# Latent chunks accumulated with the contraction outside, one small weight row at a time, and products of zeros ahead of the first

### What does this kernel compute?

```python
def mla_mixer(h, cos, sin, w_in, g_qa, w_q_up, g_kva, w_kv_up, g_qn, g_kn, w_o):
    B, S, _ = h.shape
    proj = h @ w_in                      # (512, 2048) @ (2048, 512 + 512 + 64 + 2048)
    c_q, c_kv, k_rope, gate = jnp.split(
        proj, [MLA_Q_LORA, MLA_Q_LORA + MLA_KV_LORA, MLA_Q_LORA + MLA_KV_LORA + MLA_ROPE], axis=-1)
    q = (rms_norm(c_q, g_qa) @ w_q_up).reshape(B, S, MLA_HEADS, MLA_QK)
    kv = (rms_norm(c_kv, g_kva) @ w_kv_up).reshape(B, S, MLA_HEADS, MLA_NOPE + MLA_V)
    k_nope, v = jnp.split(kv, [MLA_NOPE], axis=-1)
    k = jnp.concatenate([k_nope, jnp.broadcast_to(k_rope[:, :, None, :], ...)], axis=-1)
    ...
    return (o * jax.nn.silu(gate)) @ w_o
# then: x = x + mla_mixer(rms_norm(x, a_norm), ...), the shared keys and values, and the second layer
```

### Which lines change?

The loops of the first stage are exchanged. The weights of `ckv` now come as 16 rows of 128 x 576, one for each tile of the contraction; a row is multiplied into all four latent chunks (in four banks of PSUM) and into a fifth bank for the rotary columns, before the next row. In that fifth bank the low half of the 64 rotary columns stands beside the high half, so two products take the place of three; the two halves of the result are added afterwards. The input `xk` comes in loads of one tile, one tile, and then seven of two; the gains come after the first weight row. The first row has an order of its own: high by high needs only the high halves. The latents are evacuated together after the stage, and their sums of squares go behind the first two `cq` chunks. The order of the input halves, of the tables' banks and of the loads of squares is adapted. Ahead of everything TensorE does six products of zeros, 128 x 256. Four semaphores of the residual's loads become one.

```diff
@@ -84,15 +84,27 @@
-XK_UNITS, XK_CH = 8, 2
+XK_PARTS = (0, 1, 2, 4, 6, 8, 10, 12, 14, KD)
+XK_UNITS = len(XK_PARTS) - 1
+CKV_W = LORA + ROPE
 SQ_RING = 2
 SQUARES = [("xw", i) for i in range(4)] + [("xs", i) for i in range(2 * TT)]
-SQUARES_AFTER = {7: 2, 9: 2, 11: 1, 13: 1, 16: 1, 18: 1, 25: 1, 26: 1, 29: 1, 31: 1}
-SQUARED_AT_LATENT = {1: 2, 2: 4, 3: 5}
+SQUARES_AFTER = {13: 2, 17: 2, 21: 2, 26: 1, 27: 1, 31: 1, 32: 1, 35: 1, 37: 1}
+SQUARED_AT_KEY = {15: 2}
+SQUARED_AT_CQ = {1: 6}
 SQUARED_AT_GATE = {0: 8, 2: 10, 4: 12}
-XK_AFTER = {0: (0, 1, 2, 3), 1: (4, 5, 6, 7)}
+XK_AFTER = {0: 0, 1: 1, 2: 2, 4: 3, 5: 4, 6: 5, 8: 6, 10: 7, 12: 8}
 EARLY_AFTER = (12, 15, 18, 21, 24, 27)
-XQ_AFTER = {8: (0, 1), 9: (2, 3)}
+XQ_AFTER = {9: (0,), 10: (1,), 11: (2,), 13: (3,)}
+XQ_SPLIT = {10: 0, 11: 1, 12: 2, 14: 3}
+INPUTS = []
+for k in range(KD):
+    if k in XK_PARTS:
+        INPUTS.append(("xk", XK_PARTS.index(k)))
+    if k in XQ_SPLIT:
+        INPUTS.append(("xq", XQ_SPLIT[k]))
+KRX, KRU, KRD = 1, 2, 3
+WARM = 6
...
@@ -138,7 +150,7 @@
-        add("ckv", 2 * KL + 2)
+        add("ckv", KD)
...
@@ -252,7 +264,7 @@
-        sq_c, _ = place(at_cq, ("sq_c", [P, 2, S], F32))
+        sq_c, _ = place(at_x, ("sq_c", [P, KL, S], F32))
...
@@ -266,6 +278,7 @@
+        zeros, _ = place(at_sq, ("zeros", [P, 2 * P], F32))
...
@@ -363,10 +377,14 @@
-            return bank[j % KL]
+            return bank[j]
+
+        rope_bank, sums_bank, tables_bank = bank[KL], bank[5], bank[2:6]
 
         def out_bank(n):
 
+            if n < N_PH:
+                return bank[6 + n % 2]
...
@@ -513,12 +525,18 @@
-                sp.dma_start(raw(r, UW), io[name][i]).then_inc(ld[plan.slot[r]], 16)
-                for n in XK_AFTER.get(r, ()):
-                    sp.dma_start(xk_raw[:, XK_CH * n:XK_CH * n + XK_CH, :], io["xk"][n]).then_inc(ld_b[n], 16)
-                if (name, i) == ("ckv", 2):
+                width = CKV_W if name == "ckv" else UW
+                sp.dma_start(raw(r, width), io[name][i]).then_inc(ld[plan.slot[r]], 16)
+                if r == 0:
+                    sp.dma_start(gains[:, :], io["gains"]).then_inc(s_gains, 16)
+                if r in XK_AFTER:
+                    n = XK_AFTER[r]
+                    a, b = XK_PARTS[n:n + 2]
+                    sp.dma_start(xk_raw[:, a:b, :], io["xk"][a // 2][:, a % 2 * S:(a % 2 + b - a) * S]
+                                 ).then_inc(ld_b[n], 16)
+                if (name, i) == ("ckv", 5):
+                    sp.dma_start(pos_i[:, :], io["pos"]).then_inc(s_pos, 16)
                     sp.dma_start(cst[:, :], io["consts"]).then_inc(s_cst, 16)
-                    sp.dma_start(pos_i[:, :], io["pos"]).then_inc(s_pos, 16)
...
@@ -766,44 +786,43 @@
-            for r, inputs in XK_AFTER.items():
-                splits(r + 1)
-                for n in inputs:
-                    key_input_high(n)
-            splits(latent_unit(2, 1) + 1)
+            for k in range(KD):
+                splits(k + 1)
+                if k in XK_PARTS:
+                    key_input_high(XK_PARTS.index(k))
+                if k == 8:
+                    act.wait_ge(s_cst, 16)
+                    act.wait_ge(s_masks, 16)
+                    copy(ident_bf[:, :], ident)
+                    copy(heads[:, :], cst[:, C_HEAD:C_END])
+                    copy(mask_a[:, :, :], masks_f[:, 0:2 * S].rearrange("p (t s) -> p t s", t=2))
+                    copy(mask_b[:, :], masks_f[:, 2 * S:2 * S + WIN])
+                if k in XQ_SPLIT:
+                    query_input_high(XQ_SPLIT[k])
+                input_squares(SQUARED_AT_KEY.get(k, 0))
+            splits(unit("cq", 3))
+            input_squares(4)
+            splits(unit("cq", KL))
 
             def latents_high(j):
 
-                out_ready(N_CKV + j)
+                act.wait_ge(s_used, used(unit("ckv", KD - 1)))
                 copy(c_hi[:, j, :], latent_bank(j)[:, :], gains[:, G_KVA + j:G_KVA + j + 1]).then_inc(s_ch, 1)
-                if j >= 2:
-                    act.wait_ge(s_sum, j - 1)
-                square(sq_c[:, j % 2, :], latent_bank(j)[:, :]).then_inc(s_sqc, 1)
-
-            latents_high(0)
-            latents_high(1)
-            splits(latent_unit(3, 1) + 1)
-
-            act.wait_ge(s_cst, 16)
-            act.wait_ge(s_masks, 16)
-            copy(ident_bf[:, :], ident)
-            copy(heads[:, :], cst[:, C_HEAD:C_END])
-            copy(mask_a[:, :, :], masks_f[:, 0:2 * S].rearrange("p (t s) -> p t s", t=2))
-            copy(mask_b[:, :], masks_f[:, 2 * S:2 * S + WIN])
-            for j in range(1, KL):
-                if j > 1:
-                    latents_high(j)
-                splits(end_ckv(j))
-                input_squares(SQUARED_AT_LATENT[j])
-                if j == 1:
-                    query_input_high(0)
-                if j == 2:
-                    for n in range(1, XQ_UNITS):
-                        query_input_high(n)
-            out_ready(N_KR)
-            square(kr_sq[0:ROPE, :], latent_bank(KL)[0:ROPE, :]).then_inc(s_krsq, 1)
-            splits(end_ckv(KL))
-            input_squares(6)
+                square(sq_c[:, j, :], latent_bank(j)[:, :]).then_inc(s_sqc, 1)
+
+            def rotary_halves():
+
+                copy(kr_t1[0:ROPE, :], rope_bank[ROPE:P, :])
+                copy(kr_t1[ROPE:P, :], rope_bank[0:ROPE, :]).then_inc(s_krd, 1)
+
+            def rotary_squares():
+
+                act.wait_ge(s_krd, KRU)
+                square(kr_sq[0:ROPE, :], kr_t2[0:ROPE, :]).then_inc(s_krsq, 1)
+
+            for j in range(KL):
+                latents_high(j)
+            rotary_halves()
...
@@ -855,6 +874,9 @@
+                else:
+                    rotary_squares()
+                input_squares(SQUARED_AT_CQ.get(j, 0))
...
@@ -1134,7 +1156,12 @@
-                rest(low(r), raw(r, UW), high(r)).then_inc(s_lo, 1)
+                if name == "ckv":
+                    rest(low(r)[:, 0:LORA], raw(r, LORA), high(r)[:, 0:LORA])
+                    rest(high(r)[:, CKV_W:CKV_W + ROPE], raw(r, CKV_W)[:, LORA:CKV_W],
+                         high(r)[:, LORA:CKV_W]).then_inc(s_lo, 1)
+                else:
+                    rest(low(r), raw(r, UW), high(r)).then_inc(s_lo, 1)
...
@@ -1155,22 +1183,24 @@
-                dve.wait_ge(s_xh, n + 1)
-                for k in range(XK_CH * n, XK_CH * n + XK_CH):
+                dve.wait_ge(s_xh, input_count("xk", n))
+                for k in range(*XK_PARTS[n:n + 2]):
                     ins = rest(xk_lo[:, k, :], xk_raw[:, k, :], xk_hi[:, k, :], gains[:, G_A + k:G_A + k + 1])
                 ins.then_inc(s_xl, 1)
 
             def query_input_low(n):
-                dve.wait_ge(s_xh, XK_UNITS + n + 1)
+                dve.wait_ge(s_xh, input_count("xq", n))
                 for k in range(XQ_CH * n, XQ_CH * n + XQ_CH):
                     ins = rest(xq[:, 1, k, :], xq_raw[:, k, :], xq[:, 0, k, :], gains[:, G_A + k:G_A + k + 1])
                 ins.then_inc(s_xl, 1)
 
-            for r, inputs in XK_AFTER.items():
-                splits(r + 1)
-                for n in inputs:
-                    key_input_low(n)
-            splits(latent_unit(2, 1) + 1)
+            for k in range(KD):
+                splits(k + 1)
+                if k in XK_PARTS:
+                    key_input_low(XK_PARTS.index(k))
+                if k in XQ_SPLIT:
+                    query_input_low(XQ_SPLIT[k])
+            splits(unit("cq", KL))
...
@@ -1201,36 +1231,35 @@
-                     gains[:, G_KVA + j:G_KVA + j + 1]).then_inc(s_pd, 1)
+                     gains[:, G_KVA + j:G_KVA + j + 1]).then_inc(s_cl, 1)
+
+            def latent_mean():
+                dve.wait_ge(s_sum, KL)
+                nc.vector.tensor_scalar(lat_mean[:, :], sums_bank[:, 0:TT], 1.0 / LORA, None,
+                                        ALU.mult).then_inc(s_lat, 1)
+
+            def rotary_joined():
+
+                dve.wait_ge(s_krd, KRX)
+                nc.vector.tensor_tensor(kr_t2[:, :], rope_bank[:, :], kr_t1[:, :], ALU.add).then_inc(s_krd, 1)
+                dve.wait_ge(s_krd, KRU)
+                nc.vector.tensor_scalar(krg[:, :], kr_t2[:, :], gains[:, G_KR:G_KR + 1], None,
+                                        ALU.mult).then_inc(s_krd, 1)
 
             def latent_queries_low(j):
                 dve.wait_ge(s_cqh, j + 1)
                 rest(cq[:, j, WIN:2 * WIN], cq_raw[:, j, :], cq[:, j, 0:WIN],
                      gains[:, G_QA + j:G_QA + j + 1]).then_inc(s_cql, 1)
 
-            latents_low(0)
-            latents_low(1)
-            splits(latent_unit(3, 1) + 1)
-            for j in range(1, KL):
-                if j > 1:
-                    latents_low(j)
-                splits(end_ckv(j))
-                if j == 1:
-                    query_input_low(0)
-                if j == 2:
-                    for n in range(1, XQ_UNITS):
-                        query_input_low(n)
-                    input_mean()
```

(145 more changed lines are left out.)

### What did one profiled run look like?

How to read it: one execution, slowest core, us unless ns; L and a number is a source line. 1 busy time by engine, 2 the same in 40 slices (tenths; PEclk the granted TensorE clock), 3 DMA queues, 4 the chain that set the end, 5 groups by cost and what they waited for, 6 DMA issues and landing times.

```text
span 628.0 us, 9103 instructions; the slowest of 8 cores (621.8 to 628.0 us)
## 1 busy us (share of the span) xinstructions
PE 600.4 (96%) x3452; PEld 464.4 (74%) x3452; DVE 335.6 (53%) x628; ACT 323.5 (52%) x633; POOL 164.0 (26%) x193
## 2 busy tenths in 40 slices
PE   2899999999999998999999998999999999999997
PEld 2688899999999876888888887999963333444532
DVE  4744466698789755645645745656620334732111
ACT  5656567887787736655646545657620213332100
POOL 0382000032112462740921912334330112100000
PEclk9999999999999999999999999999999999998888
DMA  8995498966777330203212134799899999999994
GB/s 242 331 314 169 137 297 234 306 206 201 212 213 206 122 115 2 68 0 102 68 38 97 34 79 127 217 299 306 267 323 337 338 310 313 351 338 314 343 329 132
DMA packets 36940, 132.48 MB, mean 211 GB/s; under 512 B 4128, under 2 KB 4384, under 8 KB 36896
## 3 DMA queue, kind: packets, MB, share of 16 engines
q1 hardware_dynamic: 36896, 131.89, 67.2%
HBM read 131.35 MB, written 0.52 MB: 210 GB/s over the span
## 4 chain that ended last, share of the span: by engine, by line
PE 85%; DVE 6%; ACT 4%; DMA 2%; issue 1%; SPq 1%; DVEq 0%; ACTq 0%
PE bank L1685 21%; PE bank L2047 13%; PE bank L1689 10%; PE bank L1706 8%; PE bank L1708 7%; PE bank L1707 7%; PE bank L2032 4%; DMA xk_raw<-in_xk 2%; PE bank L2036 2%; PE bank L1948 2%; PE bank L1907 1%; DVE kr_l L1118 1%; DVE k_lo L1118 1%; PE bank L1910 1%; ACT k_hi L709 1%
## 5 line engine op out<-in xcount | busy, mean ns | idle before, releaser
L1118 DVE TENSOR_TENSOR low_a<-raw_a,high_a 128x1024 fp32r<-128x1024 f32 x104 | 133.2, 1298 | 60.8 <-ACT high_a L709 59.9
L709 ACT ACTIVATE high_a<-raw_a 128x1024 fp32r<-128x1024 f32 x110 | 114.1, 1056 | 38.0 <-DMA raw_a<-in_wo 22.2
L1685 PE MATMUL bank<-xq,high_a 128*128 128x384 f32 x320 | 93.7, 361 | 0.0
L1689 PE MATMUL bank<-xq,low_a 128*128 128x192 f32 x320 | 77.5, 252 | 0.0
L1685 PE MATMUL bank<-qn,high_a 128*128 128x384 f32 x256 | 74.5, 361 | 0.2
L1689 PE MATMUL bank<-qn,low_a 128*128 128x192 f32 x256 | 62.1, 252 | 1.0 <-DVE qn L1118 1.0
L1689 PEld LDWEIGHTS bank<-xq,low_a 128*128 128x128 f32 x320 | 60.9, 191 | 0.0
L1685 PEld LDWEIGHTS bank<-xq,high_a 128*128 128x128 f32 x320 | 59.7, 188 | 0.2 <-issue 0.2
L604 POOL TENSOR_TENSOR q_sql<-q_sq,q_sqh 128x192 fp32r<-128x192 f32 x24 | 18.8, 784 | 127.8 <-ACT q_sqh L714 127.8
L1706 PE MATMUL bank<-high_a,c_hi 128*128 128x512 f32 x128 | 50.8, 397 | 1.1 <-DVE kr_l L1118 1.0
L1708 PE MATMUL bank<-high_a,c_lo 128*128 128x512 f32 x128 | 50.0, 391 | 0.0
(11 more groups left out here) (276 smaller groups left out, 1199.3 us busy)
## 6 DMA issues: line engine op xcount, KB each, us to landing
raw_c<-in_bin SPq DMA_DIRECT2D x34, 512.0 KB, 9.5
raw_a<-in_gate SPq DMA_DIRECT2D x32, 512.0 KB, 4.5
raw_a<-in_wo SPq DMA_DIRECT2D x32, 512.0 KB, 6.4
raw_b<-in_bin SPq DMA_DIRECT2D x30, 512.0 KB, 9.4
raw_c<-in_wob SPq DMA_DIRECT2D x20, 512.0 KB, 18.2
raw_a<-in_qup SPq DMA_DIRECT2D x12, 512.0 KB, 4.6
raw_b<-in_wob SPq DMA_DIRECT2D x12, 512.0 KB, 18.8
raw_a<-in_ckv SPq DMA_DIRECT2D x10, 512.0 KB, 12.0
```

What stands on the lines that cost most here:

```text
L709: return nc.scalar.activation(dst, src, ACT.Copy)
L1118: return nc.vector.tensor_tensor(dst, src, high.bitcast(F32), ALU.subtract)
L1685: return nc.tensor.matmul(dst[:, 0:2 * WIN].rearrange("p (a w) -> p a w", a=2), w_hi[:, cols], both, start=first, stop=last)
L1689: return nc.tensor.matmul(dst[:, 0:WIN], w_lo[:, cols], highs, start=False, stop=False)
```

### How long did it take before?

| quantity | value |
| --- | --- |
| time, median of 3 runs | 632.35 us (630.94 to 651.3) |
| time of the profiled execution | 629.86 us |
| its span, core 0 (cores 0 to 7) | 628.0 us (621.8 to 628.0) |
| TensorE busy | 600.4 us (96%) |
| VectorE, ScalarE, GpSimd busy | 335.6, 323.5, 164.0 us |
| chain that ended last, by engine | PE 85%, DVE 6%, ACT 4%, DMA 2% |
| mean granted TensorE clock, cores 0 and 1; 2 to 7 | 0.982; 0.998 to 1.000 |
| longest wait of TensorE (for VectorE's low half of `xk`) | 11.7 us |

### What did the forecast say?

TensorE was taken to bound the kernel where the change acts. Savings of 3.7, 4 and about 3 us, less 0.5 to 1 us, were netted as some 10.5 us from about 631: 620.5 us, between 616.5 and 626.

### Faster or slower?

The changed kernel takes 643.83 us, the median of four executions between 643.3 and 645.1 us. It is slower by 1.9%, about 12 us; whether by a little more or less than 2% isn't decided.

A forecast was written before the change was run, and what follows sets the result against it.

The forecast's parts named there:

- the third term: Slow beginning of the first stage: zeros and smaller loads take back about 3 us of half-speed products and xk waits.
- an earlier start: Start of the first stage: smaller first loads move the first product from 11.65 to about 7.5 us, 4 us.
- Sixteen products fewer: First stage: 240 products become 224, 16 fewer at 0.23 us each, 3.7 us saved.
- The loss from evacuating five banks at once: End of the first stage: ScalarE evacuates beside other work; tables or fourth query chunk may wait, 0.5 to 1 us lost.
- The rival named: Path of cq: evacuations and halvings stall TensorE over 10 us, ending at 634 us; no chance of its own given.

The follow-up runs named there:

- the repeated run: The changed kernel with its six products of zeros, unchanged, measured again beside other kernels: 643.79 us.

### Why was the prediction wrong?

The kernel was forecast at 620.5 us, 10.5 us faster, and takes 643.8 us, 1.9% more than before. The main cause is the six products of zeros ahead of the first real product. They bring TensorE to full clock, 2.4 GHz, before real work starts, and in the changed kernel the real products follow within about 2 us; then the granted clock of most pairs of cores (0 and 1, 2 and 3, and so on) is taken to 0.81 at 11 us and given back only at about 170 us. That costs these cores 20 us (639.8 us against 619.6 us in one execution), and the slowest core sets the time. Call a pair limited where the mean granted clock of one of its cores is under 0.97. With the zeros, 14 of 14 executions had at least one limited pair. With none or two of them, 1 of 10 had one, and the kernel took 624.7 and 620.5 us on two chips, 0.9895 and 0.990 of the kernel before: without the warm start the change is a gain of 1%. The comparison of none with six was made on one chip, with nothing else changed.

- **The step that failed** is the third term: "the zeros and the smaller loads should take back about 3 us", with the half-speed start counted as a pure loss that zeros can only repair, and nothing charged for what a warm start brings. What the runs showed in its place is a cost of 20 us on each limited core and almost no gain. From the first real product to the next stage, the query latents, six cores at full clock needed 52.7 us on average, eight cores with two zeros 53.1 us and eight without zeros 53.0 us. At the end nothing of this is left: on one chip the cores that weren't limited had a mean span of 618.5 us with six zeros and 618.7 us without. The stretch itself did shrink: 61.9 us before, less 3.7 us of products saved and 3.2 us of sums moved, leaves 55.0 us, so where the clock stayed the term was worth 2.3 us, nearly all of it without the zeros.
- **The limit goes with real products that begin at full clock right behind the zeros; the zeros alone don't bring it.** With all six zeros and then a pause (9.4 us on core 0), in which the clock fell back to half, 2 of 48 pairs were limited. With the old loops and seventeen zeros, up to the first real product, 11 of 56 were, against 3 of 92 without zeros on that chip. That it is the clock of the first real products, and not the work of the zeros just before them, is the likelier reading but isn't shown: the runs with a pause or fewer zeros changed both. The Trainium skill, "TensorE: Matmul & The Clock Gate", section "Seeing it yourself", tells of a peak-current limiter that takes the clock to 13/16 once three cores of a die run dense matmuls, and says that zeros don't trip it. The level agrees with the 0.81 here, and the run with the pause agrees that the zeros themselves are harmless.
- **The forecast of an earlier start was right.** It put the first real product at about 7.5 us; it came at 8.49 us on one core and at 6.4 to 7.3 us on the other seven, where it had been at 10.5 to 12.9 us. The next stage began at 59.3 and 60.5 us on the two cores whose clock stayed, against 72.5 to 74.6 us before.
- **Sixteen products fewer was right**: 224 were issued instead of 240, at the same distance of 0.23 us.
- **The loss from evacuating five banks at once was mis-sized.** It was put at 0.5 to 1 us. With two zeros, three cores of eight waited 0.5 to 1.6 us for the squares, and without zeros six of eight waited 0.5 to 2.3 us. With two zeros, on two of the three, and on one whose sums were stretched, the clock then fell to half for a few microseconds, and these ended some 3.5 us behind the undisturbed ones. This is a part of why that kernel gains 6.7 us and not 10.5, as the slowest core counts: its best core gains 9.4 us over the best of the kernel before on the same chip (611.7 against 621.1). In the profiled execution the slowest core was another one, which waited 2.4 us for a load of the last weights. That the wait brought the half clock is argued from their order and not tested.
- **The terms don't add up to the forecast.** 3.7, 4 and 3 us less 0.5 to 1 us are about 10 us, not 10.5; the kernel with two zeros took 620.5 us on a chip on which the kernel before took 627.2 us, so that this equals the forecast time is luck.
- **The rival named was the wrong one.** A stall of TensorE in the query latents would have shown as waits; the slowest limited core was busy 96% of its span. The profile of before had a hint that wasn't used: cores 0 and 1 had a mean clock of 0.982 because they ran at 0.81 from about 568 us on, and one of the three times was 651.3 us. A limit that can take 20 us was there in the kernel before, and a denser and warmer start could have been given a chance of bringing more of it.

What stays open is why the exchanged loops suffer more from a full-clock start than the old ones, 36 of 56 pairs against 11 of 56, measured on different chips. The first row's order, the earlier time and the lack of pauses between rows weren't separated; pauses of 1.0 to 1.2 us just behind the first row didn't keep the limit from three of the six limited cores. Why this limit comes now and then in every kernel is open too; that it acts near the start there was seen in no trace of the kernel before.

### What carries over to other kernels?

Before warming TensorE with empty products, weigh what a warm start can gain (here under 0.5 us in its stage and nothing at the end) against a limit that real products beginning at full clock on many cores may bring; on one chip the kernel without them took 624.7 us and with them 643.8. Read the granted clock of every core and count limited pairs over many executions: a busy share of 96% looks the same at 1.00 and at 0.81, and the slowest of eight cores turns a share of two thirds of the pairs into 14 of 14 executions. Work moved off the stage that bounds, like evacuations and sums gathered at its end, must be put where the next stage doesn't wait for it: besides the wait of 0.5 to 1.6 us, the clock of the stage behind fell to half on three of eight cores.

### What did the runs show of the hardware?

- The clock was limited in pairs of cores, not by die. In the first trace after, 6 and 7 ran at 0.81 from 12 us on while 4 and 5 of the same die stayed at 1.00. The Trainium skill, "TensorE: Matmul & The Clock Gate", section "Seeing it yourself", speaks of the whole die and of a limit held while the load lasts. Here the measurement differs on both, as the clock came back between 170 and 171 us on all six limited cores, with TensorE busy all of the 20 us from 160 to 180 us on core 7.
- Under the granted clock of 0.81 the starts of two 128x512 products were 0.26 us apart, against 0.23 us at full clock: the same stretch held 154 products in place of 178.
- Dense float32 products on all eight cores alone didn't bring the limit: the kernel with two zeros stayed at 1.00 on all cores in the windows from 20 to 60 us, with TensorE busy throughout.
- In both traces of the changed kernel the limit came 4 to 5 us after the first real product: core 7 began at 6.70 us and its clock fell between 11 and 12 us, core 6 of the repeated run began at 7.44 and its clock fell between the same two.
- A pause of 4.96 us after products of zeros put the clock back to half before the first real product; pauses of 1.93 and 2.12 us were each followed by half clock, and pauses of 1.5 to 1.8 us on other cores were not.
